# Expert tiles of 32 rows instead of 64 in a two-layer diffusion trunk, on four column groups of TensorE

## The chip, the cores and the metric

The kernel runs on one core of a Trainium2 chip. The metric is the time of one execution on the device in microseconds; the median of three runs of the kernel before is 1119.46 us (1117.81 to 1120.41). The profile comes from one further execution.

## The reference

Two layers act on 256 latent tokens and, in the first layer, also on 256 context tokens, all of width 1024 in fp32. A layer is a modulated RMSNorm, one input projection, three parallel mixers (gated MLP over chunks, short convolution, attention), an output projection with a gated residual, then a second modulated norm and a mixture of experts with a gated residual. The last layer handles the latent tokens alone. The part that the change touches is the mixture of 16 experts of width 512, of which each token uses two:

```python
gates = ...                      # (n, 16), two nonzero weights per token, both in one group of four experts
for e in range(N_EXPERTS):
    a = jax.nn.silu(h @ w_gate[e]) * (h @ w_up[e])     # h (n, 1024), w_gate and w_up (1024, 512)
    out = out + gates[:, e:e + 1] * (a @ w_down[e])    # w_down (512, 1024)
```

With n = 512 tokens in layer 0 the 16 experts get 91 57 65 77 66 48 59 97 63 72 71 54 55 51 55 43 rows, with n = 256 in layer 1 they get 23 15 30 26 31 5 15 27 26 15 30 41 63 74 51 40 (the router of the reference on its inputs).

## The kernel before

Everything up to the experts is written out by hand, one instruction stream per engine, ordered by semaphores; there is no planner. After the second norm the kernel computes the router's logits, ranks each token within its two experts, and gives every expert a whole number of tiles of 64 rows (`SLOTS`), at least one. A table `tab` holds each expert's first tile. POOL scatters the normed rows to DRAM by an indirect DMA (`hsort`, line 694), sorted by expert; rows that no token fills are zero, from a fill under layer 0's attention (line 683). The first tile does not wait for the scatter: TensorE picks its rows with a 0/1 matrix (`picked`, line 1261).

A tile then goes as follows (`tile`, inner functions `gate_up`, `turn_a`, `down`). The stationary operand is 128 x 64: the tile's rows, turned, `hTe`. Gate goes to column group 0 (output partitions 0 to 63), up to column group 64, in two halves of 256 of the 512 hidden columns (line 1216). ScalarE takes the silu of the gate part of a half (904), VectorE multiplies it by the up part (1622), TensorE turns the product in two transposes (1225), VectorE copies the result back to SBUF (1625), and TensorE multiplies it by half of the down weights, 512 output columns on either column group (1234). Between the halves TensorE turns the rows of the next tile, which POOL has loaded as `hrow` (709, 1200), and VectorE copies them (1612). ScalarE copies the output (907) and stores it to `ysort` in two DMAs (910). Afterwards POOL gathers the rows back by token (719), and they are weighted and added to the residual.

TensorE runs experts in a hardware loop, and inside it a loop over that expert's tiles; the other engines loop over all tiles and don't know of experts. In the profile each fp32 product of the program stands as two matmul instructions.

The expert weights (1 MB each of gate, up and down, times two halves: six loads of 1 MB, 6.29 million bytes, per expert) go into a ring of three slots, issued by SP. The loads of experts 0 to 2 come ahead of the stage (`load_expert`, 519), those of experts 3 to 15 in a loop (`load_expert_looped`, 536): the first load of a slot waits until all gate/up products of the expert that had it are done (`s_gu`), the first down load until its down products are done (`s_d`), and each load waits for the one three places before it, so that at most three are under way. TensorE waits on each sixth of an expert by its own semaphore. The source of gate and up has 128 partition rows of consecutive model rows, `(p k) n -> p k n`; that of down is `(k p) n -> p k n`: 128 rows outermost in both.

Of the kernel before, what the change touches and what calls it, by code (L numbers as in the profile page):

```python
# [17 lines left out]
I32 = mybir.dt.int32  # L18
U32 = mybir.dt.uint32
ALU = mybir.AluOpType  # L20
# [3 lines left out]
P = 128  # L24
# [4 lines left out]
SLOTS = 64  # L29
RING = 3  # L30
# [4 lines left out]
N_CONST = 724  # L35
# [4 lines left out]
def shape_constants(head_dim):  # L40
# [12 lines left out]
        (i % 32 == np.arange(16)), np.tile(np.arange(SLOTS + 4), (P, 1)),  # L53
# [52 lines left out]
def hybrid_trunk(nc, x, c, ctx, c_ctx, w_mod, b_mod, norm1_g, norm2_g, w_in, gmlp_g, w_s, b_s,  # L106
# [22 lines left out]
    NTILE = 2 * NALL * P // SLOTS + NE  # L129
# [3 lines left out]
    FIRST = 4  # L133
    NT = [NALL if l < DEPTH - 1 else NX for l in range(DEPTH)]

    es = ExitStack()
    with es:
# [45 lines left out]
        tab = [sb(f"first_tile_{l}", [1, 32], I32) for l in range(DEPTH)]  # L183
# [89 lines left out]
        hrow = qkbuf[0:SLOTS, 0:1024]  # L273
        hTe = qkbuf[:, 1024:1536].rearrange("p (k s) -> p k s", k=KD)
        sg = qkbuf[SLOTS:P, 1536:2048]
        ae = qkbuf[0:SLOTS, 2048:2560]
        aTe = qkbuf[:, 2560:2816].rearrange("p (k s) -> p k s", k=KF)
        ysb = qkbuf[:, 2816:3328]

        picked = qkbuf[:, 2560:2816].rearrange("p (t s) -> p t s", t=NALL)  # L280
        same = qkbuf[:, 2816:3328].rearrange("p (k t s) -> p k t s", k=2, t=NALL)
# [75 lines left out]
        s_pos = Stage(sem("s_pos"), 1)  # L357
        s_zeros = sem('s_zeros')
# [11 lines left out]
        s_pick = Stage(sem('s_first_rows_picked'), 1)  # L370
        s_hrow = lsem('s_hrow')
        s_hTp = lsem('s_hTp')
# [4 lines left out]
        s_at = lsem('s_aTp')  # L377
# [3 lines left out]
        s_yd = lsem('s_ystored')  # L381
# [82 lines left out]
        def _(sp):  # L464
# [37 lines left out]
            def expert_parts(l, e, n):  # L502

                gate, up, down = (w_gate, wgate(n), KD), (w_up, wup(n), KD), (w_down, wdown(n), KF)
                for (w, d, k), hf in ((gate, 0), (up, 0), (gate, 1), (up, 1), (down, 0), (down, 1)):
                    rows_ = slice(hf * k // 2 * P, (hf + 1) * k // 2 * P)
                    order = "(k p) n -> p k n" if k == KF else "(p k) n -> p k n"
                    src = (w[l, e, rows_, :].rearrange(order, p=P) if isinstance(e, int)
                           else w[l, bass.ds(e, 1), rows_, :].rearrange("a " + order.replace("-> p k", "-> p (a k)"), p=P))
                    yield d[:, hf * k // 2:(hf + 1) * k // 2, :], src  # L510
# [11 lines left out]
            def load_expert_looped(l, e, n, use, first):  # L522
# [4 lines left out]
                for i, (dst, src) in enumerate(expert_parts(l, e, n)):  # L527
                    if i == 0:
                        sp.wait_ge(s_gu[l], first * 2)
                    elif i == 4:  # L530
                        sp.wait_ge(s_d[l], first)
# [31 lines left out]
            for l in range(DEPTH):  # L563
# [40 lines left out]
                if l + 1 < DEPTH:  # L604
                    sp.wait_ge(s_hTp[l], 1)
                    sp.wait_ge(s_hrow[l], 16)
                    load_small(l + 1)
# [30 lines left out]
        def _(pool):  # L638
# [23 lines left out]
            for l in range(DEPTH):  # L662
# [11 lines left out]
                if l == 0:  # L674
                    store_mod(range(4, 10))
                    store_mod(range(10, 12))
                    zeros = qkbuf[SLOTS:P, 1024:2048]
# [4 lines left out]
                    for n in range(NTILE):  # L682
                        pool.dma_start(hsort[n * SLOTS:(n + 1) * SLOTS, :], zeros).then_inc(s_hz, 16)
# [3 lines left out]
                if l == 0:  # L687
                    pool.wait_ge(s_hz, 16 * NTILE)

                pool.wait_ge(s_slot.sem, s_slot.at(l, 1))  # L690
                pool.sem_inc(s_pool_passed, 1)
# [6 lines left out]
                pool.wait_ge(s_pos.sem, s_pos.at(l, 1))  # L698
                total = pool.value_load(tab[l][0:1, NE:NE + 1], min_val=NE, max_val=NTILE - 1)
                pool.dma_start(hrow, hsort[SLOTS:2 * SLOTS, :]).then_inc(s_hrow[l], 16)  # L700
                if l == 0:

                    lacking = pool.value_load(tab[l][0:1, NE + 1:NE + 2], min_val=1, max_val=NTILE - NE)
                    with pool.Fori(0, lacking) as i:
                        pool.dma_start(ysort[bass.ds((i * -1 + (NTILE - 1)) * SLOTS, SLOTS), :],
                                       hsort[bass.ds((i * -1 + (NTILE - 1)) * SLOTS, SLOTS), :]).then_inc(s_yz, 16)
                with pool.Fori(1, total) as T:
                    pool.wait_ge(s_hTp[l], T + 1)
                    pool.dma_start(hrow, hsort[bass.ds((T + 1) * SLOTS, SLOTS), :]).then_inc(s_hrow[l], 16)  # L709
                if l + 1 < DEPTH:  # L710
                    nc.gpsimd.memset(qtbuf[:, 2048:4096], 0.0).then_inc(s_kz.sem, 1)
                if l == 0:
                    pool.wait_ge(s_yz, lacking * 16)
                pool.wait_ge(s_hrow[l], total * 16)
                pool.wait_ge(s_yd[l], total * 32 + 32)
# [12 lines left out]
        def _(act):  # L728
# [38 lines left out]
            for l in range(DEPTH):  # L767
# [128 lines left out]
                act.wait_ge(s_pos.sem, s_pos.at(l, 1))  # L896
                total = act.value_load(tab[l][0:1, NE:NE + 1], min_val=NE, max_val=NTILE - 1)

                act.sem_inc(s_y[l], 1)
                act.sem_inc(s_yd[l], 32)  # L900
                with act.Fori(0, total) as T:
                    for hf in range(2):
                        act.wait_ge(s_gu[l], T * 2 + (hf + 1))
                        nc.scalar.activation(sg[:, hf * 256:(hf + 1) * 256], pb[hf][0:SLOTS, 0:256], ACT.Silu).then_inc(s_si[l], 1)  # L904
                    act.wait_ge(s_d[l], T + 1)
                    act.wait_ge(s_yd[l], T * 32 + 32)
                    nc.scalar.copy(ysb, pb[4][:, :]).then_inc(s_y[l], 1)  # L907
                    act.wait_ge(s_y[l], T + 2)
                    for hf in range(2):
                        act.dma_start(ysort[bass.ds(T * SLOTS, SLOTS), hf * 512:(hf + 1) * 512],  # L910
                                      ysb[hf * SLOTS:(hf + 1) * SLOTS, :]).then_inc(s_yd[l], 16)
# [9 lines left out]
        def _(pe):  # L921
# [27 lines left out]
            for l in range(DEPTH):  # L949
# [243 lines left out]
                def model_rows(rows_, k):  # L1193

                    half = rows_[:, k // HK * MH:(k // HK + 1) * MH]
                    return half.rearrange("s (p j) -> s j p", j=HK)[:, k % HK, :]

                def turn_rows():
                    for k in range(KD):
                        mm = pe.transpose(pb[5][:, k * SLOTS:(k + 1) * SLOTS], model_rows(hrow, k), ident[0:SLOTS, 0:SLOTS])  # L1200
                    mm.then_inc(s_hTp[l], 1)

                def tile(T, n, use):

                    def arrived(part):
                        pe.wait_ge(s_we[n % RING][part], use * 16 + weights_at(l, n % RING, 0))

                    pe.wait_ge(s_hT[l], T + 1)

                    def gate_up(hf, ks):  # L1210
                        for k in ks:
                            if hf == 0 and k % HK == 0:
                                arrived(2 * (k // HK))
                                arrived(2 * (k // HK) + 1)
                            for r, w in ((0, wgate(n)), (1, wup(n))):
                                mm = pe.matmul(pb[hf][64 * r:64 * r + 64, 0:256], hTe[:, k, :], w[:, k, hf * 256:(hf + 1) * 256],  # L1216
                                               start=(k == 0), stop=(k == KD - 1), tile_position=(0, 64 * r))
# [456 lines left out]
```

## Time and profile before

| | |
|---|---|
| median of 3 runs | 1119.46 us |
| profiled execution | 1120.89 us |
| its span, first to last instruction | 1119.3 us |
| TensorE busy, mean granted clock | 969.8 us, 0.936 of 2.4 GHz |
| VectorE, ScalarE, POOL busy | 308.2, 226.0, 102.5 us |
| read from and written to HBM | 307.84 and 28.74 MB |
| layer 0's expert stage | about 364 to 647 us |
| layer 1's expert stage | about 839 to 1087 us |

Busy times of an engine are the union of its instructions. Matmuls overlap, so that the time of a row counts them once while the mean duration of one is longer than its share. The DMA share is the mean over the core's 16 DMA engines. Times in rows are microseconds from the first instruction.

### The profile page before, as it was taken

What the parts mean: (1) busy time and instruction counts of PE and PEld (TensorE: products, weight loads), DVE (VectorE), ACT (ScalarE), POOL (GpSimd) and SP (SyncE); (2) the same over time, 40 slices, a digit from 0 to 9 for tenths busy, and PEclk for the clock granted to TensorE, in tenths of its full rate; (3) what the DMA queues carried; (4) which work ended last, traced back from release to release, by engine and by line L of the source; (5) the groups of instructions that cost most, each with busy time, mean ns of one, the idle gap of its engine ahead of it and who ended that gap; (6) DMA issues with size and microseconds to landing.
All of it is one profiled execution on the core that took longest, in us unless ns stands there. A gap on an engine that the chain in (4) does not pass through costs nothing.

```text
span 1119.3 us, 16030 instructions
## 1 busy us (share of the span) xinstructions
PE 969.8 (87%) x5879; PEld 575.6 (51%) x5880; DVE 308.2 (28%) x695; ACT 226.0 (20%) x432; POOL 102.5 (9%) x174
## 2 busy tenths in 40 slices
PE   3799999999986999999999929999959988877980
PEld 2247434566446555555555516877445544544540
DVE  1104101864253111111111145357241111111113
ACT  2210102343020122122222223034021211111211
POOL 2000101004202200000000130000010000000002
PEclk9899999999995999999999969999959999999995
DMA  9977778549949698799999954646178999999973
GB/s 343 353 284 277 283 268 360 213 166 336 242 160 355 218 384 325 301 395 385 395 375 388 387 196 142 225 197 236 76 259 313 365 387 402 397 392 404 391 271 112
DMA packets 90564, 334.64 MB, mean 299 GB/s; under 512 B 9312, under 2 KB 23280, under 8 KB 74000
## 3 DMA queue, kind: packets, MB, share of 16 engines
q1 hardware_dynamic: 74112, 289.77, 67.9%
q0 software_dynamic: 10016, 33.89, 10.1%
q10 hardware_dynamic: 6400, 10.49, 2.7%
q8 instruction: 24, 0.39, 0.1%
q14 instruction: 12, 0.10, 0.0%
HBM read 307.84 MB, written 28.74 MB: 301 GB/s over the span
## 4 chain that ended last, share of the span: by engine, by line
PE 45%; DMA 18%; DVE 4%; issue 1%; ACT 1%; POOL 0%; ACTq 0%; SPq 0%; POOLq 0%; DVEq 0%
PE bank L1216 18%; DMA weight_ring<-in_w_up_dram 9%; PE bank L1234 9%; DMA weight_ring<-in_w_gate_dram 8%; PE bank L1014 3%; PE bank L1130 2%; PE bank L1017 2%; PE bank L1200 2%; PE bank L1261 2%; PE bank L1225 1%; PE bank L1092 1%; PE bank L1065 1%; DMA weight_ring<-y_by_expert,slot_numbers 1%; PE bank L1077 1%; PE bank L970 0%
## 5 line engine op out<-in xcount | busy, mean ns | idle before, releaser
L1216 PE MATMUL bank<-weight_ring,qk_tokens 128*64 128x256 f32 x2560 | 304.9, 391 | 32.6 <-DMA weight_ring<-in_w_up_dram 29.6
L1216 PEld LDWEIGHTS bank<-weight_ring,qk_tokens 128*64 128x64 f32 x2560 | 193.1, 141 | 139.8 <-issue 64.6
L1234 PE MATMUL bank<-weight_ring,qk_tokens 128*64 128x512 f32 x640 | 152.9, 598 | 0.0
L1622 DVE TENSOR_TENSOR qk_tokens<-qk_tokens,bank 64x256 f32<-64x256 f32 x80 | 33.8, 423 | 328.7 <-ACT qk_tokens L904 328.7
L1014 PE MATMUL bank<-weight_ring 128*128 128x256 f32 (+1 forms) x320 | 97.8, 464 | 4.9 <-ACT weight_ring L795 3.1
L1017 PE MATMUL bank<-weight_ring 128*128 128x512 f32 (+1 forms) x256 | 84.9, 489 | 0.0
L1130 PE MATMUL bank<-weight_ring 128*128 128x512 f32 x192 | 83.4, 594 | 1.4 <-ACT weight_ring L864 1.4
L1014 PEld LDWEIGHTS bank<-weight_ring 128*128 128x128 f32 x320 | 61.8, 196 | 40.3 <-issue 34.8
L904 ACT ACTIVATE qk_tokens<-bank 64x256 f32<-64x256 f32 x80 | 30.1, 376 | 206.2 <-PE bank L1216 205.9
L1234 PEld LDWEIGHTS bank<-weight_ring,qk_tokens 128*64 128x64 f32 x640 | 42.4, 136 | 54.2 <-issue 45.7
L904 ACT ACT_TABLE_LOAD x40 | 51.3, 1283 | 85.1 <-issue 74.9
L1017 PEld LDWEIGHTS bank<-weight_ring 128*128 128x128 f32 x256 | 48.0, 190 | 36.8 <-issue 33.5
L709 POOL DMA_DIRECT2D qk_tokens<-h_by_expert x38 | 19.5, 513 | 465.6 <-PE bank L1200 465.2
L907 ACT COPY qk_tokens<-bank 128x512 f32<-128x512 f32 x40 | 23.4, 586 | 180.4 <-PE bank L1234 180.4
L1130 PEld LDWEIGHTS bank<-weight_ring 128*128 128x128 f32 x192 | 36.2, 190 | 46.0 <-issue 44.2
L936 PE MATMUL bank<-weight_ring 128*32 128x512 f32 x384 | 48.0, 623 | 0.9 <-DMA weight_ring<-in_w_mod_dram 0.9
L1625 DVE COPY qk_tokens<-bank 128x128 f32<-128x128 f32 x80 | 23.3, 292 | 88.9 <-PE bank L1225 88.9
L1200 PE MATMUL bank<-consts_sb,qk_tokens 64*128 64x64 f32 x320 | 44.8, 280 | 0.0
L1065 PE MATMUL bank<-q_k_transposed 128*128 128x512 f32 (+1 forms) x96 | 44.2, 548 | 0.3 <-DVE q_k_transposed L1416 0.3
L1612 DVE COPY qk_tokens<-bank 128x512 f32<-128x512 f32 x42 | 29.1, 692 | 48.2 <-PE bank L1200 26.7
L1092 PE MATMUL bank<-qk_tokens,weight_ring 128*128 128x64 f32 x320 | 41.9, 270 | 0.0
L1200 PEld LDWEIGHTS bank<-consts_sb,qk_tokens 64*128 64x128 f32 x320 | 41.5, 215 | 0.0
(173 smaller groups left out, 731.4 us busy)
## 6 DMA issues: line engine op xcount, KB each, us to landing
weight_ring<-in_w_gate_dram SPq DMA_DIRECT2D x64, 1024.0 KB, 9.0
weight_ring<-in_w_up_dram SPq DMA_DIRECT2D x64, 1024.0 KB, 8.9
weight_ring<-in_w_down_dram SPq DMA_DIRECT2D x64, 1024.0 KB, 9.5
weight_ring<-in_w_mod_dram SPq DMA_DIRECT2D x24, 2048.0 KB, 8.1
weight_ring<-in_w_in_dram SPq DMA_DIRECT2D x12, 1024.0 KB, 10.0
qk_tokens<-h_by_expert POOLq DMA_DIRECT2D x40, 256.0 KB, 7.2
y_by_expert<-qk_tokens ACTq DMA_DIRECT2D x80, 128.0 KB, 7.0
weight_ring<-in_w_out_dram SPq DMA_DIRECT2D x4, 2048.0 KB, 11.7
```

Of the source, the lines that this page charges most:

```text
L904: nc.scalar.activation(sg[:, hf * 256:(hf + 1) * 256], pb[hf][0:SLOTS, 0:256], ACT.Silu).then_inc(s_si[l], 1)
L936: mm = pe.matmul(mod_bank(piece)[32 * j:32 * j + 32, :], sct[:, kh * HK + k, :], wmodbuf(m)[:, k, hf * MH:(hf + 1) * MH], start=(kh == 0 a ...
L1014: mm = pe.matmul(bank[:, 0:N], ht(l)[:, k, i * P:(i + 1) * P], win(l, kind)[:, k, :], start=(k == 0), stop=(k == KD - 1))
L1017: mm = pe.matmul(bank[:, 0:NT[l] * P], win(l, kind)[:, k, i * P:(i + 1) * P], ht(l)[:, k, 0:NT[l] * P], start=(k == 0), stop=(k == KD - 1))
L1065: pe.matmul(score_bank(i)[:, 0:n], qT[:, h // 2, t * P:(t + 1) * P], kz[:, h % 2, h // 4, k0:k0 + n], start=True, stop=True).then_inc(s_sc ...
L1092: mm = pe.matmul(pb[t % 2][:, h * HD:(h + 1) * HD], probt(l, i % 2)[:, k, :], vv[:, k0 // P + k, v0:v0 + HD], start=(k == 0), stop=(k == n ...
L1130: mm = pe.matmul(pb[2 + n % 2][:, :], mixt(l)[:, k, t * P:(t + 1) * P], wout(l)[:, hf, k, :], start=(k == 0), stop=(k == KD - 1))
L1200: mm = pe.transpose(pb[5][:, k * SLOTS:(k + 1) * SLOTS], model_rows(hrow, k), ident[0:SLOTS, 0:SLOTS])
L1216: mm = pe.matmul(pb[hf][64 * r:64 * r + 64, 0:256], hTe[:, k, :], w[:, k, hf * 256:(hf + 1) * 256], start=(k == 0), stop=(k == KD - 1), ti ...
L1234: mm = pe.matmul(pb[4][64 * r:64 * r + 64, :], aTe[:, k, :], wdown(n)[:, k, r * 512:(r + 1) * 512], start=(k == 0), stop=(k == KF - 1), ti ...
L1612: V.tensor_copy(hTe, pb[5][:, :].rearrange("p (k s) -> p k s", k=KD)).then_inc(s_hT[l], 1)
L1622: V.tensor_tensor(ae[:, hf * 256:(hf + 1) * 256], sg[:, hf * 256:(hf + 1) * 256], pb[hf][SLOTS:P, 0:256], ALU.mult).then_inc(s_a[l], 1)
```

## The change

Tiles have 32 rows, and every expert has at least two; the total is rounded up to an even number. The stationary operand is 128 x 32 and goes to four column groups of 32: gate and up in halves of 256 hidden columns (groups 0 to 3), down in quarters of 256 output columns. The order of work on TensorE is gate/up of a tile, then down of the tile before. The TensorE transposes go: VectorE turns the rows and the activations in blocks of 32 x 32, which fixes the order of the indices and with it the sources of the weight loads. Rows and outputs have two buffers each, loaded and stored by one DMA per tile with its quarter of the columns on a quarter of the partitions. The first four tiles, not one, are picked by TensorE, and they are written out ahead of the loops. The rest of `ysort` is zeroed under layer 0's attention instead of in the stage. TensorE's loop over experts is unrolled; the table moves into a corner of another buffer. Cut to its core:

```diff
-SLOTS = 64
+SLOTS = 32
-    NTILE = 2 * NALL * P // SLOTS + NE
+    NTILE = 2 * NALL * P // SLOTS + 2 * NE + 4
+    AHEAD = P // SLOTS
+    Q = D // AHEAD
+    NZ = NTILE * SLOTS // P
...
-                    rows_ = slice(hf * k // 2 * P, (hf + 1) * k // 2 * P)
-                    order = "(k p) n -> p k n" if k == KF else "(p k) n -> p k n"
-                    src = (w[l, e, rows_, :].rearrange(order, p=P) if isinstance(e, int)
+                    part = slice(hf * k // 2, (hf + 1) * k // 2)
+                    if k == KD:
+                        src = (w[l, e].rearrange("(p k) n -> p k n", p=P)[:, part, :] if isinstance(e, int)
+                               else w[l, bass.ds(e, 1)].rearrange("a (p k) n -> p a k n", p=P)[:, 0, part, :])
+                    else:
+                        src = (w[l, e].rearrange("(g c k) n -> c g k n", c=2, k=k)[:, :, part, :] if isinstance(e, int)
+                               else w[l, bass.ds(e, 1)].rearrange("a (g c k) n -> a c g k n", c=2, k=k)[0, :, :, part, :])
                     yield d[:, hf * k // 2:(hf + 1) * k // 2, :], src
...
+                    for n in range(NZ):
+                        pool.dma_start(hsort[n * P:(n + 1) * P, :], zeros).then_inc(s_hz, 16)
+                    for n in range(2 * NE * SLOTS // P, NZ):
+                        pool.dma_start(ysort[n * P:(n + 1) * P, :], zeros).then_inc(s_yz, 16)
...
+                with pool.Fori(0, pairs) as n:
+                    for i in range(2):
+                        pool.wait_ge(s_hT[l], n * 2 + (3 + i))
+                        pool.dma_start(hrow[i], hsort[bass.ds((n * 2 + (AHEAD + i)) * SLOTS, SLOTS), :].rearrange("s (q n) -> q s n", q=AHEAD)
+                                       ).then_inc(s_hrow[i][l], 16)
...
+                def silu(T):
+                    act.wait_ge(s_gu[l], T + 1)
+                    nc.scalar.activation(sg, pb[0][0:2 * SLOTS, 0:Q], ACT.Silu).then_inc(s_si[l], 1)
+
+                def store_rows(T, i, stored):
+                    act.wait_ge(s_d[l], T + 1)
+                    if stored is not None:
+                        act.wait_ge(s_yd[i][l], stored * 16)
+                    nc.scalar.copy(ysb[i], pb[4][:, 0:Q]).then_inc(s_y[l], 1)
+                    act.wait_ge(s_y[l], T + 2)
+                    tile_rows = slice(T * SLOTS, (T + 1) * SLOTS) if isinstance(T, int) else bass.ds(T * SLOTS, SLOTS)
+                    act.dma_start(ysort[tile_rows, :].rearrange("s (q n) -> q s n", q=AHEAD), ysb[i]).then_inc(s_yd[i][l], 16)
...
+                def gate_up(T, n, use, first):
+                    pe.wait_ge(s_hT[l], T + 1)
+                    if not isinstance(T, int):
+                        pe.wait_ge(s_a[l], T)
                     for k in range(KD):
+                        if first and k % HK == 0:
+                            arrived(n, 2 * (k // HK), use)
+                            arrived(n, 2 * (k // HK) + 1, use)
+                        for g in range(4):
+                            w, f = (wgate(n), wup(n))[g // 2], (g % 2) * Q
+                            mm = pe.matmul(pb[0][32 * g:32 * g + 32, 0:Q], hTe[:, k * SLOTS:(k + 1) * SLOTS],
+                                           w[:, k, f:f + Q], start=(k == 0), stop=(k == KD - 1), tile_position=(0, 32 * g))
+                    mm.then_inc(s_gu[l], 1)
+
+                def down(T, n, use, first):
+                    pe.wait_ge(s_aT[l], T + 1)
                     pe.wait_ge(s_y[l], T + 1)
+                    for k in range(KF):
+                        if first and k % 2 == 0:
+                            arrived(n, 4 + k // 2, use)
+                        for g in range(4):
+                            mm = pe.matmul(pb[4][32 * g:32 * g + 32, 0:Q], aTe[:, k * SLOTS:(k + 1) * SLOTS],
+                                           wdown(n)[:, k, g * Q:(g + 1) * Q], start=(k == 0), stop=(k == KF - 1), tile_position=(0, 32 * g))
                     mm.then_inc(s_d[l], 1)
+
+                def later_tiles(lo, hi, n, use):
+                    with pe.Fori(lo + 1, hi) as T:
+                        gate_up(T, n, use, False)
+                        down(T - 1, n, use, True)
...
+                for e in range(1, NE):
+                    lo = hi
+                    gate_up(lo, l + e, e // RING + 1, True)
+                    if e == NE - 1:
+                        pe.wait_ge(s_tot.sem, s_tot.at(l, 1))
+                    hi = first_tile_index(e + 1)
+                    down(lo - 1, l + e - 1, (e - 1) // RING + 1, False)
+                    later_tiles(lo, hi, l + e, e // RING + 1)
+                down(hi - 1, NE - 1 + l, (NE - 1) // RING + 1, False)
...
+                def turn_rows(i, loaded):
+                    dve.wait_ge(s_hrow[i][l], loaded * 16)
+                    V.transpose(hTe.rearrange("p (b s) -> p b s", b=KD), in_blocks(hrow[i], KD)).then_inc(s_hT[l], 1)
+
+                def product(T):
+                    dve.wait_ge(s_si[l], T + 1)
+                    if not isinstance(T, int) or T > 0:
+                        dve.wait_ge(s_aT[l], T)
+                    V.tensor_tensor(ae, sg, pb[0][2 * SLOTS:P, 0:Q], ALU.mult).then_inc(s_a[l], 1)
+                    dve.wait_ge(s_a[l], T + 1)
+
+                def turn_a():
+                    for c in range(2):
+                        ins = V.transpose(aTe[c * 2 * SLOTS:(c + 1) * 2 * SLOTS, :].rearrange("p (k s) -> p k s", k=KF),
+                                          in_blocks(ae, KD)[:, c * KF:(c + 1) * KF, :])
+                    ins.then_inc(s_aT[l], 1)
...
+                with dve.Fori(0, pairs) as n:
+                    for i in range(2):
+                        dve.wait_ge(s_gu[l], n * 2 + (4 + i))
+                        turn_rows(i, n + 1)
+                        product(n * 2 + (3 + i))
+                        dve.wait_ge(s_d[l], n * 2 + (3 + i))
+                        turn_a()
```

## Rows read from the trace of the kernel before

**Rows 1.** The page, parts 1 and 3: engines; DMA queues (packets, MB, share).

```profile
PE 969.8 (87%) x5879; PEld 575.6 (51%) x5880; DVE 308.2 (28%) x695; ACT 226.0 (20%) x432; POOL 102.5 (9%) x174
...
q1 hardware_dynamic: 74112, 289.77, 67.9%
...
q10 hardware_dynamic: 6400, 10.49, 2.7%
```

**Rows 2.** Table of stretches: length, busy us (instructions) per engine, clock, DMA share, GB/s.

```profile
364.00:646.00 282.00, 281.43 (x2114) 163.35 (x2116) 48.77 (x115) 58.41 (x90) 18.15 (x33) 0.99 0.94 355
...
850.00:1040.00 190.00, 159.99 (x1142) 92.92 (x1140) 26.43 (x62) 33.33 (x50) 6.68 (x13) 0.96 1.02 391
```

**Rows 3.** Chain of waits in layer 1's expert stage: start us, us, what.

```profile
848.82 4.92 DMA weight_ring<-in_w_gate_dram
...
1039.98 3.67 PE bank L1216 x32
```

**Rows 4.** Timeline, TensorE, layer 0's expert stage: start us, us, what, count.

```profile
347.80 15.20 PE L1261 MATMUL bank<-qk_tokens,q_k_transposed 128*128 128x64 f32 x64 [4.75 <-DVE qk_tokens L1603]
...
512.60 5.35 PE L1216 MATMUL bank<-weight_ring,qk_tokens 128*64 128x256 f32 x48
...
524.73 5.35 PE L1216 MATMUL bank<-weight_ring,qk_tokens 128*64 128x256 f32 x48
...
645.00 1.94 PE L1234 MATMUL bank<-weight_ring,qk_tokens 128*64 128x512 f32 x8
```

**Rows 5.** Timeline and one line's durations (ns): TensorE instructions on four column groups.

```profile
33.77 3.64 PE L936 MATMUL bank<-weight_ring 128*32 128x512 f32 x32
...
208.21 1.92 PE L936 MATMUL bank<-weight_ring 128*32 128x512 f32 x16
...
317.96 0.63 PE L1155 MATMUL bank<-weight_ring,router_w_sb 128*16 128x128 f32 x16
...
L1155 PE MATMUL bank<-weight_ring,router_w_sb x96: 269/273/421, 318.0 to 820.1; 128*16 128x128 f32 x96
```

**Rows 6.** Timeline of SP's issue instructions (rows outermost: 128, 128, 128, 16, 8, 2, 6, 128, 128).

```profile
182.01 2.86 SPq L519 DMA_DIRECT2D weight_ring<-in_w_down_dram  x2
...
325.68 0.89 SPq L519 DMA_DIRECT2D weight_ring<-in_w_down_dram  x2
...
371.66 0.37 SPq L490 DMA_DIRECT2D q_k_transposed<-in_w_s_dram  x1
...
375.18 0.43 SPq L495 DMA_DIRECT2D q_k_transposed<-in_b_mod_dram  x1
375.66 0.32 SPq L496 DMA_DIRECT2D q_k_transposed<-in_norm_g_dram  x1
376.02 0.25 SPq L497 DMA_DIRECT2D q_k_transposed<-in_gmlp_g_dram  x1
376.31 0.27 SPq L498 DMA_DIRECT2D q_k_transposed<-in_conv_w_dram  x1
...
810.33 0.89 SPq L519 DMA_DIRECT2D weight_ring<-in_w_down_dram  x2
...
1070.82 2.91 SPq L536 DMA_DIRECT2D weight_ring<-in_w_down_dram  x2
```

**Rows 7.** DMA issues: destination, source, count, size, median us from issue to landing.

```profile
weight_ring<-in_w_down_dram SPq DMA_DIRECT2D x64, 1024.0 KB, 9.5
```

**Rows 8.** Groups by line and shape: count, busy us, mean ns of one, idle before.

```profile
L904 ACT ACT_TABLE_LOAD x40 | 51.3, 1283 | 85.1 <-issue 74.9 <-DVE gate_weights L1607 10.2
...
L904 ACT ACTIVATE qk_tokens<-bank 64x256 f32<-64x256 f32 x80 | 30.1, 376 | 206.2 <-PE bank L1216 205.9
...
L1622 DVE TENSOR_TENSOR qk_tokens<-qk_tokens,bank 64x256 f32<-64x256 f32 x80 | 33.8, 423 | 328.7 <-ACT qk_tokens L904 328.7
...
L1130 PE MATMUL bank<-weight_ring 128*128 128x512 f32 x192 | 83.4, 594 | 1.4 <-ACT weight_ring L864 1.4
```

More of the change, by code:

```diff
@@ L271, in hybrid_trunk, with in_blocks @@
         h2 = qtbuf[:, :].rearrange("p (t n) -> p t n", t=NALL)
[L273 to L281, printed above, removed]
+        hrow = [qkbuf[:, (4 + i) * Q:(5 + i) * Q] for i in range(2)]
+        hTe = qkbuf[:, 6 * Q:7 * Q]
+        sg = qkbuf[2 * SLOTS:P, 7 * Q:8 * Q]
+        ae = qkbuf[0:2 * SLOTS, 7 * Q:8 * Q]
+        ysb = [qkbuf[:, (8 + i) * Q:(9 + i) * Q] for i in range(2)]
+        aTe = qkbuf[:, 2 * Q:2 * Q + P]
+        picked = qkbuf[:, 0:2 * Q].rearrange("p (t s) -> p t s", t=NALL)
+        zeros = qkbuf[:, 2560:3584]
+        def in_blocks(ap, n):
+            return ap.rearrange("p (i b) -> p b i", b=n)
         ident = cst[:, C_ID:C_ID + P]
@@ L380, in hybrid_trunk @@
         s_y = lsem('s_y')
-        s_yd = lsem('s_ystored')
+        s_yd = [lsem(f's_ystored_{i}') for i in range(2)]
         s_g2 = Stage(sem("s_g2"), 32)
@@ L528, in load_expert_looped @@
                     if i == 0:
[L529 removed]
+                        sp.wait_ge(s_gu[l], first)
                     elif i == 4:
@@ L894, in _ @@
                 nc.scalar.activation(work(l, rt0, 16 * NT[l]), pb[1][:, 0:16 * NT[l]], ACT.Sigmoid).then_inc(s_sig.sem, 1)
-                act.wait_ge(s_pos.sem, s_pos.at(l, 1))
-                total = act.value_load(tab[l][0:1, NE:NE + 1], min_val=NE, max_val=NTILE - 1)
                 act.sem_inc(s_y[l], 1)
[L900 to L904, printed above, removed]
+                act.wait_ge(s_yz, 16 * (NZ - 2 * NE * SLOTS // P))
@@ new lines, in _ @@
+                silu(0)
+                for T in range(1, AHEAD):
+                    silu(T)
+                    store_rows(T - 1, (T - 1) % 2, None if T < 3 else 1)
+                act.wait_ge(s_tot.sem, s_tot.at(l, 1))
+                pairs = act.value_load(tab[l][0:1, NE + 1:NE + 2], min_val=NE - 2, max_val=NTILE // 2 - 4)
+                with act.Fori(0, pairs) as n:
+                    for i in range(2):
+                        silu(n * 2 + (4 + i))
+                        store_rows(n * 2 + (3 + i), 1 - i, n + (1 + i))
@@ L1251, in expert @@
-                def expert(e, use, n):
-                    lo = pe.value_load(tab[l][0:1, bass.ds(e, 1)], min_val=0, max_val=NTILE)
-                    hi = pe.value_load(tab[l][0:1, bass.ds(e + 1, 1)], min_val=0, max_val=NTILE)
-                    with pe.Fori(lo, hi) as T:
-                        tile(T, n, use)
-                pe.wait_ge(s_pick.sem, s_pick.at(l, 1))
-                for k in range(KD):
-                    for t in range(NT[l]):
-                        mm = pe.matmul(pb[5][:, k * SLOTS:(k + 1) * SLOTS], model_rows(h2[:, t, :], k), picked[:, t, :],
-                                       start=(t == 0), stop=(t == NT[l] - 1))
@@ new lines, in turn_a @@
+                def turn_a():
[3 more added lines that the diff above has]
+                    ins.then_inc(s_aT[l], 1)
+                dve.wait_ge(s_first.sem, s_first.at(l, 1))
+                first_rows(0)
+                for T in range(AHEAD - 1):
+                    dve.wait_ge(s_gu[l], T + 1)
+                    first_rows(T + 1)
+                    product(T)
+                    if T > 0:
+                        dve.wait_ge(s_d[l], T)
+                    turn_a()
@@ L1628, in _ @@
+                dve.wait_ge(s_gu[l], pairs * 2 + 4)
+                product(pairs * 2 + 3)
+                dve.wait_ge(s_d[l], pairs * 2 + 3)
+                turn_a()
                 if l + 1 < DEPTH:
```

167 lines of the change are left out of this document (56 added, 111 removed).

## The prediction, made before the result was known

> **What bounds the kernel now.** I read the busy shares first, then a table of stretches, then the chain of waits, then one tile's timeline. TensorE is busy 87% of the span and the DMA engines carry 290 MB on SP's queue [rows 1]; a share of the whole cannot say which of them ends last, so the stretches decide. In layer 0's expert stage (364 to 646) TensorE is busy 281.4 of 282.0 us while the DMA share is 0.94; in layer 1's (850 to 1040) the DMA share is 1.02 and TensorE has gaps [rows 2]. The chain of waits agrees for layer 1: gate and up loads, one after the other, from 848.82 to 1039.98, eleven experts, 191 us, 17.4 us for an expert of 6.29 MB, and matmuls again after that [rows 3]. A tile of 64 rows takes 12.13 us (512.60 to 524.73) [rows 4], and there are 23 of them in layer 0 and 17 in layer 1 (the reference's router on its inputs, rounded up by 64 per expert). So layer 0 is paid by TensorE's tile, layer 1 by the bytes of weights.
>
> **The change, part by part.**
>
> Tiles. Rounded up by 32 with at least two per expert, and to an even total, the same router counts give 40 tiles in layer 0 and 34 in layer 1. A tile has 64 gate/up and 32 down instructions of 256 columns (each fp32 product is two), on four column groups, and no transposes. The nearest rows with four groups: 32 instructions of 512 columns in 3.64 us against 16 in 1.92, so 107.5 ns each, and half of it, 54 ns, for 256 columns; and 16 of 128 columns in 0.63 us, of which one alone takes 0.27, so they start 24 ns apart and starting is no limit at 54 [rows 5]. Bounds of a tile: 96 x 54 = 5.2 us, and 10.7 us if four groups gave no more than two do now (5.35 us for 48, 111 ns) [rows 4]. I take 5.4. Layer 0: 40 x 5.4 = 216 us where 23 x 12.13 = 279 stood; layer 1: 184 for 206.
>
> What lies beside it. After a gate/up product ScalarE's silu takes 0.38 us and VectorE's product 0.42 [rows 8]; VectorE's row turn before it is an operation that rows of before do not show (a 32x32 turn of 128x256 elements). From below it costs its share of a plain pass over as many elements, 0.42; from above I allow twice, 0.85. Silu, turn and product in line are 0.4 to 1.7 us plus waits, and the down product of the tile before, 32 x 54 ns = 1.7 us, runs on TensorE meanwhile: that is what hides them, which is what "late" does. Without that cover they would cost some 1.3 us a tile. The ScalarE table load (1.28 us, once per tile now [rows 8]) stays once per two tiles, behind the store and before the next silu, 3.5 us of matmuls long. The first rows are picked by 16 instructions of 512 columns at 434 ns, 6.9 us, for the 15.2 us of before [rows 4, 8]: 8 us less before the first tile of layer 0, 4 in layer 1. The new zero fill (17 + 9 loads of 512 KB against 32 + 9 of 256 KB) adds 2.8 MB on POOL's queue, 7 us of DMA at 391 GB/s [rows 2], behind layer 0's out-projection; I take nothing, 0 to 7.
>
> The loads. Gate and up keep 128 partition rows outermost on both sides. The down load does not. Its destination is still 128 partitions, but its source is now "c g k n" with c = 2 outermost, then 64, then runs of 8 KB: one megabyte whose slowest index counts to two. A transfer must be dealt out to the 16 engines along some index, and every weight load of before has 128 outermost, so the trace does not say what happens with two. It has one hint: SP's issue instruction. For loads whose outermost index counts 128, 16, 8, 6 and 2 it takes 0.37, 0.43, 0.32, 0.27 and 0.25 us [rows 6], shorter with fewer rows, as if fewer engines had to be told. I take it that the outermost index is what is dealt out, so that a down load goes by two engines. That is where I chose, and all depends on it.
>
> The Trainium skill, "DMA: Bandwidth & Descriptors", section on why a DMA increments its semaphore by 16, says the same as a rule: the number of engines is the largest up to 16 that divides both sides' slowest dimension, and from SP they are the lowest-numbered ones. No run here shows it for a large transfer; by it the time would be the one forecast below.
>
> Price of two engines. In the saturated stretch 16 engines moved 391 GB/s, 24.4 each [rows 2]; over the span SP's queue moved 289.77 MB in 67.9% of 16 x 1119.3 us, 23.8 each [rows 1]. A down half (1.05 MB) is then 0.52 MB on either engine: 21.5 us instead of some 9.5 [rows 7]. An expert is 43.0 for its two halves, and the same two engines carry their sixteenth of gate and up, 4.19 MB / 16 / 24.4 = 10.7. The output store of a tile (128 KB) is one transfer now, with 4 outermost: on four engines, 1.3 us on each. So 53.7 us an expert and 1.3 a tile, where 17.4 an expert stood. TensorE's 13.5 us an expert lie wholly beside it: nothing of the gain above arrives.
>
> Layer 0: down loads of expert 1 are issued at 325.7 [rows 6]. From there the two engines have 15 experts' downs (645), gate and up of 14 (150), and 40 stores (54): 849 us. Before them expert 0's down (182.0) keeps the two engines until about 225; the last four modulation loads are issued behind it, and TensorE uses the first of these at 208 [rows 5]: with its own share of bytes some 25 us later. 325.7 + 25 + 849 = 1200 where the last tile ends at 646.9: +553. Layer 1: downs of expert 1 from 810.3 [rows 6], 645 + 13.5 x 10.7 + 34 x 1.3 = 835, so 1645 where the last load landed at about 1073.4 + 9.5 = 1083 [rows 6, 7]: +562. The profiled execution took 1120.9 us, its span 1119.3, and the median is 1119.5, so the sum may stand on the median: 1119.5 + 553 + 562 = 2235. Two engines that wait a little between loads would add, a faster pace of an engine that is alone would take away; I say 2230.
>
> **Rivals.**
>
> B, the loads are dealt evenly whatever their outermost index (by bytes, or by a later index): the other side, faster. For it: weight loads whose two sides count 128 outermost would spread over 16 engines under either way of dealing, so what the trace has of large loads can't exclude this one. Against it: the issue times. Then layer 0 becomes bound by the bytes. First tile 8 us earlier, at 356; expert 0's three tiles done at 371, where loads into its slot start; 13 experts x 17.4 = 226; 597, and 5 for the last tile: 602 instead of 647, -45. Layer 1 was bound by bytes to the end (last load 1083, last tile 1087) and stays so: 0 to +4. With a little for the zero fill, 1077; own range 1060 to 1100.
>
> C, only the small transfers suffer: the output stores sit on four engines, the down loads do not. The point from which it decides is a DMA-paced expert: the busiest engine then has 2.1 to 2.5 stores more per expert. By bytes 1.3 us each; by the packets of today's stores (6400 in 2.7% of 16 engines' span, 75 ns each, 32 or more to an engine) [rows 1] 2.4. Period 17.4 + 2.7 to 6. Layer 0 ends at 637 to 680, layer 1 gains 35 to 70: 1145 to 1220, say 1175. For it: the store's outermost 4; against: nothing would spare the down loads.
>
> D, four column groups don't run four at once for 256 columns, so that a tile keeps 10.7 us: layer 0 428 + 356 = 784, +137, layer 1 34 x 10.7 = 364 for 248, +116: 1375. Rows 5 speak against it.
>
> **How the numbers follow.** Forecast 0.58, B 0.30, C 0.09, D 0.03. Own range of the forecast: an engine that paces a tenth faster than 24.4 while most others rest takes 155 of the 1684 us off, and idle gaps of 6 us at each of 30 experts put 180 on: 2080 to 2415. B holds more than 2 in 10 and lies on the other side, so the range has to reach it: 1065 to 2415. Differences under 0.2% can't be told from none here. Faster 0.29 (B), the same 0.01, slower 0.70.
>
> **What would show it.** Right: down loads with 20 us and more from issue to landing, gate loads not much longer than now; a DMA share of 0.2 to 0.4 in both expert stages with about 120 GB/s; 54 to 58 us per expert; TensorE waiting for the down load, its granted clock mostly at 1.2 GHz; tiles of 5.4 us when they run warm. Wrong: down loads landing in 9 to 10 us, 390 GB/s through both stages, layer 0's expert stage near 245 us (B). A period of 20 to 23 us per expert with a share below 0.9 would be C, 48 instructions of 256 columns still taking 5.3 us D. A row turn above 1.7 us, or rows arriving later than two tiles after their request, would show my cover to be too thin; both stay hidden while the forecast holds.

## The result and the profile after

The changed kernel takes 2266.8 us (median of four runs, 2263.6 to 2267.9) against 1118.9 for the kernel before (1117.8 to 1120.4) beside it: 2.025 times, 95% interval 2.022 to 2.029. The forecast was 2230. The profiled execution has a span of 2261.8 us, and rows below are of that one. In the new kernel's numbering gate/up is line 1224, down 1236, the silu 906, the copy of the output 913, the product 1633, the turns of rows and activations 1627 and 1638, and SP's loads are 530 (written out) and 547 (looped).

The page, for [rows 1]: busy time by engine, DMA queues, the chain by line, groups of instructions.

```profile
span 2261.8 us, 22552 instructions
PE 1001.4 (44%) x9231; PEld 553.4 (24%) x9231; DVE 372.7 (16%) x825; ACT 178.9 (8%) x422; POOL 119.1 (5%) x185
...
q1 hardware_dynamic: 65024, 289.80, 37.3%
...
q10 hardware_dynamic: 9768, 9.70, 1.3%
...
DMA weight_ring<-in_w_down_dram 53%; DMA weight_ring<-in_w_up_dram 12%; DMA weight_ring<-in_w_gate_dram 6%; DMA weight_ring<-in_w_mod_dram 4%; PE bank L1031 4%; PE bank L1147 4%; PE bank L1034 3%; PE bank L953 1%; PE bank L1109 1%; PE bank L1082 1%; SPq L498 1%; SPq L501 1%; PE bank L1094 1%; PE bank L1236 1%
...
L1236 PE MATMUL bank<-weight_ring,qk_tokens 128*32 128x256 f32 x2368 | 207.0, 495 | 988.0 <-DMA weight_ring<-in_w_down_dram 984.6
L1224 PE MATMUL bank<-weight_ring,qk_tokens 128*32 128x256 f32 x4736 | 346.7, 451 | 133.0 <-DMA weight_ring<-in_w_up_dram 111.5
...
L1638 DVE STREAM_TRANSPOSE qk_tokens<-qk_tokens 64x128 f32<-64x128 f32 x148 | 60.1, 406 | 1074.5 <-PE bank L1236 1073.2
...
L1627 DVE STREAM_TRANSPOSE qk_tokens<-qk_tokens 128x256 f32<-128x256 f32 x66 | 42.8, 649 | 376.8 <-PE bank L1224 355.4
```

TensorE is busy 32 us longer than before and 44% of the span instead of 87%. The down product alone is preceded by 988.0 us of idle time, 984.6 of it ended by the down load. The same bytes go over SP's queue (289.80 MB), but the packets' time is 37.3% of 16 engines' span, not 67.9%. That the average is so low while TensorE waits for DMA is what to notice: no page shows engines one by one, and a few busy ones among idle ones look like this.

A stretch of layer 0's expert stage, for [rows 2]: length, busy time of each engine, clock, DMA share, GB/s. It moved 120 GB/s where [rows 2] have 355 and 391, at a granted clock of 0.62, near the lower of its levels (1.2 of 2.4 GHz), TensorE being busy 31% of the stretch.

```profile
500.00:1100.00 600.00, 187.86 (x2512) 98.34 (x2512) 49.08 (x104) 19.43 (x52) 17.62 (x26) 0.62 0.37 120
```

The chain of waits in layer 1 (start, us, what), for [rows 3]. One expert after the other is 7.7 us of a gate load and 45 to 49 of down loads, 56.3 us for an expert (1503.08 to 2178.87 are twelve) where 17.4 stood, and the last down load ends 37.8 us before the kernel does.

```profile
1503.08 48.36 DMA weight_ring<-in_w_down_dram
1551.59 7.65 DMA weight_ring<-in_w_gate_dram
1559.26 49.22 DMA weight_ring<-in_w_down_dram
...
2171.13 7.72 DMA weight_ring<-in_w_gate_dram
2178.87 45.17 DMA weight_ring<-in_w_down_dram
```

SP's issue instructions in layer 0 (start, us, line), for [rows 6]. The gate load behind a pair of down loads keeps SP for 17.60 us here, where an issue takes 0.33 otherwise. Nine of the twelve such loads of the loop in layer 0 take 17.6 to 19.7 us, the other three 0.3. With the down load 128 outermost (the second experiment) no load of the loop takes over 1.3 us.

```profile
180.18 3.02 SPq L530 DMA_DIRECT2D weight_ring<-in_w_down_dram  x2
...
537.12 3.45 SPq L547 DMA_DIRECT2D weight_ring<-in_w_down_dram  x2
543.16 17.60 SPq L547 DMA_DIRECT2D weight_ring<-in_w_gate_dram  x1
567.44 0.34 SPq L547 DMA_DIRECT2D weight_ring<-in_w_up_dram  x1
```

### The profile page after: what moved, and what is told of

It reads as the page before. It is cut to its first block, busy times and chain, and to the rows that moved or that the text cites. A ratio compares the mean times of both kernels' runs of the same rounds, so it can differ in the third digit from the quotient of the medians.

```text
span 2261.8 us, 22552 instructions
## 1 busy us (share of the span) xinstructions
PE 1001.4 (44%) x9231; PEld 553.4 (24%) x9231; DVE 372.7 (16%) x825; ACT 178.9 (8%) x422; POOL 119.1 (5%) x185
## 3 DMA queue, kind: packets, MB, share of 16 engines
q1 hardware_dynamic: 65024, 289.80, 37.3%
## 4 chain that ended last, share of the span: by engine, by line
DMA 75%; PE 16%; another core or an unknown queue 3%; SPq 2%; DVE 1%; issue 1%; ACT 0%; POOL 0%; POOLq 0%; ACTq 0%; DVEq 0%
DMA weight_ring<-in_w_down_dram 53%; DMA weight_ring<-in_w_up_dram 12%; DMA weight_ring<-in_w_gate_dram 6%; DMA weight_ring<-in_w_mod_dram 4%; PE bank L1031 4%; PE bank L1147 4%; PE bank L1034 3%; PE bank L953 1%; PE bank L1109 1%; PE bank L1082 1%; SPq L498 1%; SPq L501 1%; PE bank L1094 1%; PE bank L1236 1%
## 5 line engine op out<-in xcount | busy, mean ns | idle before, releaser
L1236 PE MATMUL bank<-weight_ring,qk_tokens 128*32 128x256 f32 x2368 | 207.0, 495 | 988.0 <-DMA weight_ring<-in_w_down_dram 984.6
L1224 PE MATMUL bank<-weight_ring,qk_tokens 128*32 128x256 f32 x4736 | 346.7, 451 | 133.0 <-DMA weight_ring<-in_w_up_dram 111.5
L1236 PEld LDWEIGHTS bank<-weight_ring,qk_tokens 128*32 128x32 f32 x2368 | 94.2, 135 | 1085.8 <-DMA weight_ring<-in_w_down_dram 570.7
L1224 PEld LDWEIGHTS bank<-weight_ring,qk_tokens 128*32 128x32 f32 x4736 | 188.5, 128 | 288.3 <-issue 205.1
L1638 DVE STREAM_TRANSPOSE qk_tokens<-qk_tokens 64x128 f32<-64x128 f32 x148 | 60.1, 406 | 1074.5 <-PE bank L1236 1073.2
L913 ACT COPY qk_tokens<-bank 128x256 f32<-128x256 f32 x74 | 27.5, 372 | 1186.5 <-PE bank L1236 1124.1
L715 POOL DMA_DIRECT2D qk_tokens<-h_by_expert x66 | 45.0, 682 | 1411.5 <-DVE qk_tokens L1627 1300.2
L1627 DVE STREAM_TRANSPOSE qk_tokens<-qk_tokens 128x256 f32<-128x256 f32 x66 | 42.8, 649 | 376.8 <-PE bank L1224 355.4
L1109 PEld LDWEIGHTS bank<-qk_tokens,weight_ring 128*128 128x128 f32 x320 | 39.5, 191 | 0.8 <-DVE weight_ring L1453 0.2
L862 ACT ACTIVATE weight_ring<-bank,minus_max 128x512 f32<-128x512 f32 (+1 forms) x48 | 29.6, 616 | 46.0 <-DVE minus_max L1474 46.0
L1473 DVE TENSOR_REDUCE score_max<-bank 128x1 f32<-128x512 f32 (+1 forms) x48 | 28.8, 600 | 1.2
```

Of the source, the lines that this page charges most:

```text
L715: pool.dma_start(hrow[i], hsort[bass.ds((n * 2 + (AHEAD + i)) * SLOTS, SLOTS), :].rearrange("s (q n) -> q s n", q=AHEAD)).then_inc(s_hrow[ ...
L1109: mm = pe.matmul(pb[t % 2][:, h * HD:(h + 1) * HD], probt(l, i % 2)[:, k, :], vv[:, k0 // P + k, v0:v0 + HD], start=(k == 0), stop=(k == n ...
L1224: mm = pe.matmul(pb[0][32 * g:32 * g + 32, 0:Q], hTe[:, k * SLOTS:(k + 1) * SLOTS], w[:, k, f:f + Q], start=(k == 0), stop=(k == KD - 1), ...
L1236: mm = pe.matmul(pb[4][32 * g:32 * g + 32, 0:Q], aTe[:, k * SLOTS:(k + 1) * SLOTS], wdown(n)[:, k, g * Q:(g + 1) * Q], start=(k == 0), sto ...
L1627: V.transpose(hTe.rearrange("p (b s) -> p b s", b=KD), in_blocks(hrow[i], KD)).then_inc(s_hT[l], 1)
L1638: ins = V.transpose(aTe[c * 2 * SLOTS:(c + 1) * 2 * SLOTS, :].rearrange("p (k s) -> p k s", k=KF), in_blocks(ae, KD)[:, c * KF:(c + 1) * K ...
```

## The experiments

Theory T: the down load's source with 2 outermost puts it on two DMA engines, and the rest of the change has little to do with the time. The rivals are that other parts are needed for it (the tiles, the small transfers on four engines), or that it is the addresses and not the count that matters. Each run stood beside the kernel before on its own chip (1119.3 to 1119.8).

**The one line alone.** The kernel before, with the new source of the down load and nothing else:

```diff
-  rearrange("(k p) n -> p k n")                         # down, 128 outermost
+  rearrange("(g c k) n -> c g k n", c=2, k=4)[:, :, part, :]
```

> The kernel before with nothing but the down source changed to 'c g k n' with c = 2 outermost (its down weights then stand in another order, so that the output is not the reference's). Theory: the slowdown comes from this one line, two engines carry a down load, 53.7 us for an expert and no stores on four engines: 1119 + 499 + 516 = about 2135, 2080 to 2250. Rival: tiles, late down or small transfers are needed for it: under 1300.

Measured 2242.1 us (two runs), 2.00 times the kernel before. Its chain:

```profile
1051.64 47.75 DMA weight_ring<-in_w_down_dram
...
1099.54 7.41 DMA weight_ring<-in_w_gate_dram
...
1107.12 47.27 DMA weight_ring<-in_w_down_dram
```

One line carries 1123 of the change's 1148 us. As to the place, T holds; the size was 107 us low, since an expert takes not 53.7 us but 56.2 in layer 0 and 55.6 in layer 1 (means of twelve; 55.5 in the lines shown), and layer 0 ends later than worked out.

**The one line undone.** The changed kernel with the down source `(p k) n -> p k n`, 128 outermost:

> The changed kernel with one thing else: the down load's source is (p k) n -> p k n, 128 rows outermost, the same runs of 8 KB and the same bytes. The hidden rows then meet the wrong activations, so the output is not the reference's. Theory (the outermost index of 2 puts a down load on two engines): the loads spread again, down lands in 9 to 10 us, and the time falls to 1060 to 1100 us (1077). If the stores on four engines matter too: 1145 to 1220. Rival (small tiles, row loads or late downs are what costs): stays above 2000.

Measured 1197.8 us (1192.4 to 1201.6), ratio 1.070 (1.065 to 1.075). So 1069 us go, and T holds again. But 79 above the kernel before stay, where rival B of the prediction has 1077 and rival C 1175. Down loads land in 9.4 us now; what holds the kernel is another transfer, the store of a tile's output, which is 27% of the chain that ended last:

```profile
630.97 20.75 DMA y_by_expert<-qk_tokens
651.75 0.38 ACT qk_tokens L913
652.13 0.14 issue
652.26 3.64 PE bank L1236 x32
```

ScalarE waits for an output buffer. The store of 128 KB, whose outermost index counts 4, is under way for 20.75 us, and with two buffers that allows no more than a tile per 10 us for as long as it lasts.

**Stores, then row loads, over more rows.** The down source stays at 128 outermost and the hidden columns of gate and up go to the column groups as two runs of 128, so that the weights meet their columns again. The first kernel has the stores as below, the second the row loads (`hrow`, POOL) in the same way too.

```diff
-  act.dma_start(ysort[tile_rows, :].rearrange("s (q n) -> q s n", q=4), ysb[i])
+  for q in range(4):      # 32 rows outermost; the counts waited for are four times as high
+      act.dma_start(ysort[tile_rows, q * Q:(q + 1) * Q], ysb[i][q * 32:(q + 1) * 32, :])
```

> Built on the kernel with the down source 128 outermost (1197.8 us). The order of hidden columns is changed so that the output is the reference's again, and a tile's output store is four DMAs of 32 rows outermost instead of one of 4 outermost; the semaphore counts are four times as high. Theory S: what was left of the slowdown is the store, 32 packets on each of four engines behind 1 MB loads, 20.75 us in the chain where two output buffers give it about 10; spread over 16 engines it lands in 3 to 8 us and the pace of the bytes returns: 1060 to 1110. Rival R: the row loads (4 outermost too) or the 1 KB packets themselves are what costs: 1160 to 1200. Rival W: the reordered columns slow the matmuls: over 1200.

> As the one with 128 outermost and stores by four DMAs, and the row load of a tile is four DMAs of 32 rows outermost too. Theory S (the store alone cost): within 1% of that kernel, 1060 to 1110. Rival R (row loads on four engines cost as well, by their bytes on the busiest engines, 1.3 us a tile by 24.4 GB/s): up to 40 us below it.

Measured 1126.0 us with the stores (ratio 1.0065, 1.0042 to 1.0088) and 1099.5 with both (1098.3 to 1100.9; ratio 0.9828, 0.9812 to 0.9845). The stores were 72 of the 98 us, so they were not the whole as theory S had it (1126.0 lies above its 1060 to 1110), and the row loads the other 26. A store by four is both 32 rows outermost and four transfers of 32 KB, and which of the two helps is not separated. The stretch 400 to 600, first with stores alone, then with both:

```profile
400.00:600.00 200.00, 168.82 (x2816) 108.26 (x2816) 55.96 (x118) 21.77 (x59) 20.36 (x30) 0.91 1.02 365
```

```profile
400.00:600.00 200.00, 171.65 (x2952) 132.07 (x2943) 59.41 (x124) 23.23 (x62) 61.50 (x121) 0.95 1.02 396
```

The share is 1.02 in both, the rate 365 and 396 GB/s, so with the row loads spread the same busy time moves more. Why is not shown: four engines held up by row loads would leave the others idle at times, and the share does not show that. The second is the version that beats both kernels, by 1.7% against before. It is paced by the bytes, in layer 0 from 373.75 to 601.77, 17.5 us an expert (gate/up is line 1226 here, down 1238):

```profile
373.75 5.09 DMA weight_ring<-in_w_gate_dram
378.86 9.90 DMA weight_ring<-in_w_up_dram
...
585.90 7.21 DMA weight_ring<-in_w_gate_dram
593.13 8.64 DMA weight_ring<-in_w_up_dram
601.91 3.64 PE bank L1226 x32
605.55 2.67 PE bank L1238 x32
608.22 3.45 PE bank L1226 x64
611.67 1.77 PE bank L1238 x32
614.39 1.98 PE bank L1238 x32
```

**The same edit with the down load left as it is.**

> The changed kernel with its down load left on 2 outermost, and every output store and row load as four DMAs of 32 rows outermost. Theory: the two engines that carry the down loads paced the kernel, and stores and row loads on four engines took 1.3 us each from them (5.37 us by bytes on one engine, a quarter of it on each of four); spread over 16 they take 0.34: 74 stores and 66 row loads x 1.0 = 135 us less, 2130, 2100 to 2170. Rival: these small transfers fit into gaps of the two engines between down loads: 2240 to 2275.

Measured 2223.1 us (two runs): 44 us less, not 135. That is 0.31 us for each of 140 transfers, where the expectation had 1.0 (1.3 on four engines less 0.34 on sixteen), and it lies outside the ranges of both theories. That part of these transfers fits beside the down loads is the likely reason, not a measured one.

**More engines.** The changed kernel with the source `(g c k) n -> c g k n` and c = 4, 8 and 16 instead of 2.

> The changed kernel with c = 4 in place of 2 in the down load's source (the output is not the reference's). Theory: four engines carry a down load; an expert costs 21.5 us for downs, 10.7 for gate and up, 3.4 for stores, 36 us instead of 57; 30 experts x 21.5 less: about 1620 us (1560 to 1680). Rival (a load with few outermost rows is slow for another reason than its share of the engines): no proportion, near 2267 or near 1100.

> c = 8 (the output is not the reference's). Theory: eight engines; 10.7 us for downs, 10.7 for gate and up, up to 3.4 for stores, 22 to 25 us an expert: 2267 less 30 x 32 to 35: 1220 to 1310 us.

> The changed kernel with the down source 'c g k n' with c = 16 outermost (output not the reference's). Theory N, the number of engines alone counts: 16 engines, so as with 128 outermost, 1185 to 1215. Rival M: runs with c = 4 and 8 took 1740 and 1568 where proportional engines gave 1620 and 1270, with a high DMA share at a low rate, and two loads of 64 partitions took 1360; if packets take longer when an engine's packets sit on neighbouring partitions or the packets under way go to few of them, 16 outermost (8 neighbouring partitions an engine) takes 1260 to 1450.

Measured 1740.3, 1567.9 and 1302.8 us. The order is the one that T wants (2267, 1740, 1568, 1303), the sizes are not: 4 were to give at most 1680, 8 at most 1310, and 16 are 105 us slower than 128 outermost. With c = 4 the down loads still hold the kernel, at 38.7 to 39.9 us an expert (SP's down issues, means of twelve in layers 1 and 0) for the 36 expected. With 8 and 16 they no longer do. The chain that ended last, by line, for c = 8 and then c = 16, starts with the output store:

```profile
DMA y_by_expert<-qk_tokens 54%; PE bank L1031 6%; PE bank L1147 5%; DMA weight_ring<-in_w_mod_dram 5%; PE bank L1034 4%; PE bank L1224 3%; PE bank L1236 3%; PE bank L953 2%; PE bank L1109 2%; PE bank L1082 2%; PE bank L1253 1%; PE bank L1094 1%; ACT qk_tokens L913 1%; DMA weight_ring<-y_by_expert,slot_numbers 1%; DMA weight_ring<-in_w_up_dram 1%
```

```profile
DMA y_by_expert<-qk_tokens 43%; PE bank L1031 7%; PE bank L1034 6%; PE bank L1147 6%; PE bank L1224 6%; PE bank L1236 4%; DMA weight_ring<-in_w_mod_dram 3%; PE bank L953 3%; PE bank L1109 2%; PE bank L1082 2%; PE bank L1094 1%; PE bank L1253 1%; ACT qk_tokens L913 1%; DMA weight_ring<-y_by_expert,slot_numbers 1%; DVE qk_tokens L1621 1%
```

With 128 outermost it is 27%. So these two times are largely set by how long a store is under way beside the weight loads (28.6 to 35.4 us with c = 8 between 590 and 759), and are no clean measure of the number of engines; the expectation for 8 had priced a store by its bytes alone. The engines are slower at their work, too. Parts 3 of four kernels, SP's queue: c = 8; c = 16; 128 outermost; 128 outermost with small transfers spread.

```profile
q1 hardware_dynamic: 65408, 289.80, 63.4%
```

```profile
q1 hardware_dynamic: 65920, 289.80, 70.2%
```

```profile
q1 hardware_dynamic: 65920, 289.80, 66.3%
```

```profile
q1 hardware_dynamic: 65920, 289.80, 68.5%
```

Share x 16 x span (1564.1, 1300.5, 1193.1, 1096.7 us) is the engines' time for the same bytes: 15.9, 14.6, 12.7 and 12.0 ms, so 18.3, 19.8, 22.9 and 24.1 GB/s an engine while it is at work. In the changed kernel itself it is 21.5, with c = 4 20.7. The last of the four has its small transfers spread, so c = 8 and 16 are to be held against the 22.9.

**Is it the count as written, or the order in memory?** The source is `(c g k) n -> c g k n`: written as 2 x 64 or 16 x 8 rows, but row after row the same addresses as with 128 outermost.

> The changed kernel with the down source written 'c g k n' of '(c g k) n', c = 2: the same addresses to the same partitions as with 128 outermost, only written as 2 x 64 rows (output not the reference's). Theory: the outermost count of the description decides: 2220 to 2290, as the changed kernel. Rival: the distance of the two streams in memory decides, or the description is merged into 128 rows: 1185 to 1215.

> The same with c = 16: addresses and partitions as with 128 outermost, written as 16 x 8 rows (output not the reference's); the run with 16 outermost in the strided order took 1302.8. Theory M, an engine that writes 8 neighbouring partitions is slower: 1260 to 1320. Rival A, the strided source addresses were what cost 100 us: 1190 to 1215, provided that the one with 2 x 64 rows is slow (else both are merged into 128 rows and it says nothing).

Measured 1196.4 and 1198.0 us (1193.9 to 1202.5), as with 128 outermost. Here my theory as written fell: an outermost index of 2 costs nothing if the two indices step evenly through memory. SP's issue of expert 1's down loads, here for 2 x 64 rows that follow one another and then for the strided c = 16, shows the likely reason:

```profile
323.95 0.80 SPq L530 DMA_DIRECT2D weight_ring<-in_w_down_dram  x2
```

```profile
324.29 1.20 SPq L530 DMA_DIRECT2D weight_ring<-in_w_down_dram  x2
```

0.80 us is also what it takes for 128 outermost: the two indices are probably folded into one of 128 before anything is dealt out. Then the second run is the first over again, and the 105 us of c = 16, which come by way of the later stores, belong to its order in memory (rows 256 KB apart for neighbouring partitions) or to what each engine gets of it; the two are not told apart.

**Split by hand.** The source order of the change (c = 2) as two DMAs of 64 partitions each, so that 64 is outermost in both; then the same with stores and row loads by four.

```diff
-  yield d[:, part, :], w[l, e].rearrange("(g c k) n -> c g k n", c=2, k=4)[:, :, part, :]
+  for c in range(2):
+      yield d[64 * c:64 * c + 64, part, :], w[l, e].rearrange("(g c k) n -> c g k n", c=2, k=4)[c, :, part, :]
```

> The changed kernel, exact output: each down half is loaded by two DMAs of 64 partitions, the outermost index of 2 taken out of the transfer, semaphores counted twice. The source rows are walked in the very order of the changed kernel. Theory: as e1, within 10 us, 1060 to 1110. Rival (the order in which the source is read, 64 groups a stride apart, is slow in HBM): stays near 2267 while e1 falls.

> The changed kernel with its down half as two DMAs of 64 partitions (1360.1 us) and stores and row loads as four DMAs each. Theory P: loads that go to 64 partitions run at some 250 GB/s whatever else is there, and the expert stays at 25 to 28 us: 1290 to 1350. Rival Q: the 1360 were the late stores, as with 128 outermost (1197.8 against 1099.5 now): 1090 to 1130.

Measured 1360.1 us (1350.9 to 1364.4) and 1243.5 (1237.8 to 1247.0). Against the changed kernel the split alone brings 907 us: the same addresses go to the same partitions, and only that 2 is no longer outermost (a half is then two transfers of 512 KB). This is the cleanest evidence that the outermost 2 is what costs. The 1360.1 are held by late stores as well (44% of the chain). With stores and row loads spread it is the gate and up loads again (47%), but 144 us are left above 1099.5, the source order and the split of the down load being the difference. That second kernel runs at 310 GB/s with all engines at work (share 1.03), and neither of my two expectations for it held (1290 to 1350, 1090 to 1130):

```profile
420.00:600.00 180.00, 132.82 (x2100) 81.06 (x2092) 41.57 (x88) 16.47 (x44) 43.78 (x88) 0.88 1.03 310
```

An engine at work moves 18.8 and 20.0 GB/s in these two, as slow as with c = 8 and 16. What the four have in common is the source order (neighbouring partitions 32 to 256 KB apart instead of 16), but the split also halves the partitions of a load. Which of the two costs is open.

## Why the prediction was right

**Two engines, one line.** The line is right, and shown: alone it gives 2242, without it the kernel takes 1198, and cut in two by hand 1360. The two engines are right as far as is known, by the rate alone. I had chosen this by a hint, and the hint does not hold. Expert 0's pair of down loads is issued in 3.02 us where [rows 6] have 2.86, longer, not shorter; issue time is no count of engines. That exactly two are used was seen in no row. What speaks for it is the rate, with the one line alone: 1.05 MB of down and 0.26 of gate and up for either engine in 55.6 to 56.2 us are 23.6 to 23.3 GB/s, near the pace of [rows 1] (23.8).

The rule of the Trainium skill ("DMA: Bandwidth & Descriptors", section on why a DMA increments its semaphore by 16) gives the same forecast, and the trace agrees with it for 2 outermost (56.3 to 57.4 us an expert). By it 64 outermost twice, or 16, go by 16 engines like 128. Measured are 1243.5 against 1099.5 and 1302.8 against 1197.8, so the number of engines was not all here. The rule speaks of the pattern as the instruction carries it, which agrees with 2 x 64 consecutive rows being fast, if they are folded first.

**The sum.** Two terms erred against each other. Engine pace: 24.4 GB/s was the rate of a saturated stretch; an expert took 57.4 us in layer 0 (down loads issued at 537.12 and 1111.37, ten experts apart) and 56.3 in layer 1, and without small transfers on four engines 55.4 and 55.1 (means of twelve), not 53.7. With these spread, the kernel still lies 1104 us above before, where the sum without its 100 us of stores has 1015: 89 too low. Stores: 100 in the sum, 44 gained by spreading them, row loads included: 56 too high. The 44 are not all that these transfers cost, since spread they still put some 0.34 us each on the two engines (an estimate from 24.4 GB/s, 48 us for 140); with these counted to them and not to the pace, the pace was 41 too low and the small transfers 8 too high. That the total was off by only 37 us is partly luck either way: the sum had no term for row loads, and its pace was too fast. By place, layer 0 ends at 1225.2 instead of 1200; layer 1's down loads go from 1388.98 to 2224.04, 835 us, as worked out. Of the 25 us in layer 0, 4.7 are its start (355.42 instead of 350.7: TensorE's wait for the modulation load, ended at 235.60, is 29.6 us, for 25) and the rest is pace, 869.8 us for 849. The tail behind the last load grew by 1.5.

**Cover and tiles.** Right. A tile takes 5.18 us when warm (1049.65 to 1054.83 in the best version), for 5.4; the row turn 649 ns, between 0.42 and 0.85; silu 375 ns. The pick of the first rows was too cheap at 6.9 us: its 16 matmuls take 9.9 (345.67, best version).

**Rival C, at 0.09 the least looked at,** named the right transfer with the wrong mechanism. I priced the stores' bytes and packets on four engines (1.3 to 2.4 us each). What decides with an even down load is how long a store is under way, 20.75 us, because only two output buffers stand behind it. The time came out inside the range (1197.8 for 1145 to 1220) for another reason, which is luck.

**Rival B** is what the repaired kernel is: 1099.5, against 1077. Its byte-paced stretch in layer 0 was right (601.8, for 597). Wrong was one tile of 5 us behind it: the last expert's tiles all wait for its last up load, and TensorE runs on to 616.4, 14.6 us. For layer 1 I had taken the bytes as what ends it, by the last down load of [rows 6] at 1070.82. In the repaired kernel that pair is issued at 1038.75 and the last tile ends at 1063.1, so TensorE's last tiles end this layer too; from the end of layer 0 it takes 446.7 us, for 440 before. Together they are 21 of the 22 us.

## What to carry to other kernels

Look at the order of the outermost indices whenever a load's source is rearranged: bytes and number of DMAs stayed the same here while an expert's loads went from 17.4 to 56 us, and an index order that is free in the arithmetic (which hidden column goes to which partition) should be chosen so that the load keeps 128 evenly spaced rows. A low mean DMA share with an engine waiting for DMA is the sign. For small transfers behind a few buffers, price the time under way beside saturating loads, not the bytes; that cost 72 us with 4 rows outermost and went with 32.

## What the runs showed beyond that

- SP's issue instruction itself stalls behind a down load with 2 outermost: 17.60 us for one gate load (0.33 otherwise) and 19.20 us for one small load at 428.00, which took 0.37 before [rows 6]. That it waits for the engines it feeds is likely, not shown. Everything later in SP's order waits with it, also transfers that have nothing to do with the slow ones.
- All engines at work is not all engines at full pace: 396, 365 and 310 GB/s were all measured at a share of 1.02 to 1.03. Bytes have to be read beside the share.
